# A scan loop's order of work: own columns behind the low-rank part, and one key block split in two halves

### Which function is being tuned?

```python
h = rms_norm(x, g_norm) * (1 + scale) + shift
proj = h @ w_in                                   # D_MODEL 1024, SEQ 2048
qa, ka, va, ga, qb, kb, vb, gb, za, zm = split_columns(proj)
log_alpha = log_sigmoid(za @ w_alpha + b_alpha) / 16        # za has 16 columns
# gated linear attention, by chunks of 64 tokens:
cum = cumsum(log_alpha); total = cum[:, :, -1]
k_dec = kb * exp(total - cum); kv = k_dec^T vb
state = exp(total) * state + kv;  o = qb @ state
...
out = x + gate * ((sigmoid(zm_a) * (ya @ w_br_a) + sigmoid(zm_b) * (yb @ w_br_b)) @ w_out)
return rms_norm(out, final_norm_g)
```

### What does the change do?

TensorE's key block 9 is computed in two halves, the second behind the logits of pair 3. On VectorE `own_scaled` and `own_low` move from the end of step p to step p+1, behind `low_rank`; only the last parts' `own_low` stays where it was in step 7. On ScalarE the h_hi copies move likewise, behind `log_terms` and ahead of `log_decay_high`.

```diff
             rms_rows()
-            scan_step(4, lambda: keys(9), lambda: None)
+            scan_step(4, lambda: keys(9, range(0, 4)), lambda: keys(9, range(4, KB)))
             for p in range(5, PAIRS):
                 scan_step(p, lambda: keys(2 * p), lambda: keys(2 * p + 1))
...
                 low_rank(p - 1)
                 if p > OWN:
                     w_low(2)
                     w_low(3)
+                else:
+                    own_scaled(OWN_PARTS.get(p - 1, ()))
+                    own_low(OWN_PARTS.get(p - 2, ()))
                 if 2 * p + 2 < BLOCKS:
                     cols_low(2 * p + 2)
...
                 if p + 1 < OWN:
                     rms_pair(p + 1)
-                own_scaled(OWN_PARTS.get(p, ()))
-                if p < OWN:
-                    own_low(OWN_PARTS.get(p - 1, ()))
...
                 log_terms(p - 1)
+                for k in OWN_PARTS.get(p - 1, ()):
+                    act.wait_ge(h_scaled, k + 1)
+                    A(h_hi[:, k, :], h_raw[:, k, :], ACT.Identity, bias=shift[:, k:k + 1]).then_inc(h_hi_ready, 1)
                 log_decay_high(p - 1)
...
                     seed_pair(p + 1)
-                for k in OWN_PARTS.get(p, ()):
-                    act.wait_ge(h_scaled, k + 1)
-                    A(h_hi[:, k, :], h_raw[:, k, :], ACT.Identity, bias=shift[:, k:k + 1]).then_inc(h_hi_ready, 1)
```

### Where does the old version spend its time?

One profiled execution on the slowest core, in us unless ns is written; L12 is line 12 of the kernel. 1 busy time (PEld: TensorE's weight loads), 2 busy tenths in 40 slices (PEclk: granted clock), 3 DMA queues, 4 the chain that ended last, 5 costly groups with the idle time before them and its releaser, 6 DMA issues.

```text
span 343.1 us, 5170 instructions; the slowest of 8 cores (337.9 to 343.1 us)
## 1 busy us (share of the span) xinstructions
PE 306.8 (89%) x1990; PEld 258.7 (75%) x1990; DVE 220.7 (64%) x460; ACT 169.1 (49%) x317; POOL 27.0 (8%) x31
## 2 busy tenths in 40 slices
PE   4076979999989999999999899899999999799991
PEld 3075968676756666668997678788899999799791
DVE  2749976854597898954665865728665514655834
ACT  4316139956375564634534665425635625534412
POOL 0000000000000000000001011100000000556132
PEclk9555899999999999999999989999999999999998
DMA  7999999659775897000706520077062496375103
GB/s 211 327 320 318 323 342 334 217 158 299 221 228 168 213 308 274 2 1 3 232 19 241 143 104 0 2 246 235 13 241 70 188 285 230 154 246 182 63 2 122
DMA packets 17420, 62.48 MB, mean 182 GB/s; under 512 B 1986, under 2 KB 2676, under 8 KB 17140
## 3 DMA queue, kind: packets, MB, share of 16 engines
q1 hardware_dynamic: 16836, 60.78, 53.2%
q10 hardware_dynamic: 560, 1.38, 1.5%
HBM read 61.10 MB, written 1.05 MB: 181 GB/s over the span
## 4 chain that ended last, share of the span: by engine, by line
PE 63%; DVE 16%; DMA 7%; ACT 7%; issue 3%; POOL 2%; SPq 1%; POOLq 0%; DVEq 0%; ACTq 0%
PE bank L541 16%; PE bank L543 15%; PE bank L542 15%; PE bank L650 8%; DMA ada_scale<-in_ada_t 6%; DVE w_lo L1170 4%; DMA w_raw<-in_w_panels 2%; ACT w_hi L1538 1%; DVE ada_scale L995 1%; PE bank L633 1%; PE bank L587 1%; DVE gate_tiles L995 1%; DVE xt_lo L1039 1%; ACT squares L1514 1%; POOL m_lo L517 1%
## 5 line engine op out<-in xcount | busy, mean ns | idle before, releaser
L1170 DVE TENSOR_TENSOR w_lo<-w_raw,w_hi 128x1024 fp32r<-128x1024 f32 x52 | 63.1, 1243 | 42.3 <-ACT w_hi L1538 42.2
L1538 ACT ACTIVATE w_hi<-w_raw 128x1024 fp32r<-128x1024 f32 x52 | 53.2, 1052 | 7.8 <-DMA w_raw<-in_w_panels 7.6
L541 PE MATMUL bank<-h_hi,w_hi 128*128 128x256 f32 (+1 forms) x192 | 56.3, 293 | 0.1
L543 PE MATMUL bank<-h_hi,w_lo 128*128 128x256 f32 (+1 forms) x192 | 54.7, 285 | 0.0
L542 PE MATMUL bank<-h_lo,w_hi 128*128 128x256 f32 (+1 forms) x192 | 54.7, 285 | 0.0
L541 PEld LDWEIGHTS bank<-h_hi,w_hi 128*128 128x128 f32 x192 | 36.7, 191 | 1.1 <-issue 0.8
L542 PEld LDWEIGHTS bank<-h_lo,w_hi 128*128 128x128 f32 x192 | 36.7, 191 | 0.3 <-issue 0.2
L543 PEld LDWEIGHTS bank<-h_hi,w_lo 128*128 128x128 f32 x192 | 36.7, 191 | 0.0
L541 PE MATMUL bank<-wkz_hi,xt_hi 128*128 128x272 f32 x96 | 30.8, 321 | 4.1 <-DVE wkz_lo L1012 3.6
L543 PE MATMUL bank<-wkz_hi,xt_lo 128*128 128x272 f32 x96 | 29.8, 311 | 0.0
L542 PE MATMUL bank<-wkz_lo,xt_hi 128*128 128x272 f32 x96 | 29.8, 310 | 0.0
(11 more groups left out here) (247 smaller groups left out, 671.6 us busy)
## 6 DMA issues: line engine op xcount, KB each, us to landing
w_raw<-in_w_panels SPq DMA_DIRECT2D x52, 512.0 KB, 6.3
xt_raw<-in_x_cols SPq DMA_DIRECT2D x12, 512.0 KB, 11.3
xr_raw<-in_x_rows SPq DMA_DIRECT2D x12, 512.0 KB, 9.0
gate_tiles<-in_ada_t SPq DMA_DIRECT2D x8, 512.0 KB, 7.5
ada_shift<-in_ada_t SPq DMA_DIRECT2D x3, 1024.0 KB, 18.2
ada_scale<-in_ada_t SPq DMA_DIRECT2D x2, 1024.0 KB, 14.9
xt_raw_more<-in_x_cols SPq DMA_DIRECT2D x4, 512.0 KB, 6.6
h_raw<-in_x_own SPq DMA_DIRECT2D x1, 1280.0 KB, 7.6
```

What stands on the lines that cost most here:

```text
L541: mm(o, a_hi, b_hi, start=start, stop=False)
L543: return mm(o, a_lo, b_hi, start=False, stop=stop)
L1170: V.tensor_tensor(w_lo[:, r], w_raw[:, r], w_hi[:, r].bitcast(F32), ALU.subtract).then_inc(w_ready, 1)
L1538: A(w_hi[:, q % RING], w_raw[:, q % RING], ACT.Copy).then_inc(w_hi_ready, 1)
```

### How long did it take before?

| what | before |
|---|---|
| time, median of 3 runs | 345.01 us (343.83 to 345.53) |
| profiled execution: its own time | 345.01 us |
| its span, slowest core (2) / fastest core (7) | 343.1 / 337.9 us |
| TensorE matmuls busy, core 2 | 306.8 us, 89% |
| VectorE busy / ScalarE busy | 64% / 49% |
| chain that ended last: PE / DVE / ACT | 63% / 16% / 7% |
| granted TensorE clock, 100.48 to 146.00 us | 1.00 |
| TensorE (PE) busy, 100.48 to 115.88 us (step 5) | 15.02 of 15.40 us |
| PE busy, 115.88 to 130.90 us (step 6) | 14.38 of 15.02 us |
| PE busy, 130.90 to 146.00 us (step 7) | 15.10 of 15.10 us |

### What happened to the run time?

New time over old: 0.988, so faster.

| what | before | after |
|---|---|---|
| time, median (4 runs each, taken side by side) | 344.42 us (343.07 to 345.53) | 340.45 us (339.39 to 341.46) |
| ratio after / before, 95% interval | | 0.988 (0.984 to 0.9919) |
| profiled execution: its own time | 345.01 us | 339.48 us |
| its span, slowest core / fastest core | 343.1 / 337.9 us | 337.7 / 334.5 us |
| TensorE waits listed between 90 and 185 us | 2.0 us | none |

What follows compares the result with a forecast made beforehand. TensorE was taken to bound the scan, so only its waits could be won: 1.1 + 0.3 + 0.6 = 2.0 us, less 0.2 us, so 345.0 - 1.8 = 343.2 us, with a range of 341.4 to 345.2 us.

Steps and rivals of the forecast that it cites:

- What bounds the scan: Scan steps 4 to 7: TensorE runs almost without a gap at full granted clock, so only its waits can be won.
- The 0.2 us that steps 6 and 7 were to give back: Steps 6 and 7 of the scan: 0.2 us taken off the 2.0 us gain for what they may give back.
- The split of key block 9: Step 4: pair 3's logits, logarithms, la and la_lo come about 1.5 us earlier, so the 1.1 us wait should vanish.
- The moved own columns: Steps 5 and 6: zaT finishes over 2 us earlier, removing 0.6 us; la_lo comes earlier, removing 0.3 us in step 5.
- Just in time: Step 6: la_lo comes just in time for the decay sums, against more than 1 us ahead of need in step 5.
- the feared 4.0 us of ScalarE's h_hi copies ahead of la_hi: Three steps: if all 4.0 us delayed the decay sums, net 2.0 us slower, 347.0 us; slower by over 0.5%: chance 0.10.
- 1.1 + 0.3 + 0.6 = 2.0 us: Steps 4, 5 and 6: the three waits of TensorE from the waits view, all won, sum to 2.0 us.
- the later waits of TensorE follow its own work and move with it: TensorE's later waits: they follow its own work and move with it; no gain or loss was counted for them.

### Why was the prediction wrong?

The forecast was 343.2 us, 1.8 us faster; measured was 340.45 beside 344.42 us. The direction was right, and the forecast gain was less than half of the measured one. Of the 2.75 us between 343.2 and 340.45, 0.6 us is the starting point (345.0 us was taken for the kernel before, 344.42 was measured beside the change), 0.7 us the scan and 0.8 us the clock, both on the mean core; the last 0.7 us is not told apart from scatter of the slowest core.

**What bounds the scan.** The prediction said that TensorE bounds steps 4 to 7 of the scan and that only its waits can be won. For the scan that held: after the change steps 5, 6 and 7 take 14.70 us each on all cores, the same as step 7, which had no wait, took before. The 0.2 us that steps 6 and 7 were to give back did not come.

**The split of key block 9** was to bring the logits 1.5 us earlier and so take away a wait of 1.1 us in step 4. Step 4 became 1.16 us shorter on 5 of 8 cores. On the others VectorE then waited for a gate tile that had not landed, up to 0.97 us in that profile (1.35 us in a second one); this wait stands between the low-rank part and la in VectorE's order, and the prediction had not counted it. With the split alone, step 4 gained 0.8 us on the mean core.

**The moved own columns** were to take away 0.3 us in step 5 and 0.6 us in step 6. With the move alone, these steps gained 0.67 and 0.87 us on every core. The mechanism was as told: zaT moved ahead of h_raw and h_lo, la_lo ended 1.5 us ahead of the sums in step 5 (108.73 and 110.19 us) and 0.07 us ahead in step 6 (124.82 and 124.89). "Just in time" was right, and the feared 4.0 us of ScalarE's h_hi copies ahead of la_hi cost nothing: both steps came down to 14.70 us.

**The first term that failed** is the sum "1.1 + 0.3 + 0.6 = 2.0 us", with 0.2 us taken off. It took the waits view's idle times as the loss. From start to start of the same matmuls, the loss was 1.16 + 0.67 + 0.87 = 2.70 us, of which the change won 2.5 us on the mean core, the gate tiles taking the rest. Of the missing 0.7 us, 0.35 us stood ahead of step 5's logits, with no idle time on a matmul at all; only their weight load showed 0.92 us of waiting for zaT. The rest is that idle time is counted from a modelled end of the matmul before: 0.06 to 0.24 us at each wait.

**The second step that failed** is "the later waits of TensorE follow its own work and move with it". The waits did, but not the clock. In the kernel before 13 of 16 profiled cores fell to 1.2 GHz for some 3 us behind the attention's waits, with the change 4 of 16, and a core with the fall takes 47.9 instead of 46.4 us there: 0.8 us on the mean core. What decides it is where the attention comes in time. All changes of a core's clock lie on one even grid, and in eight profiles of six kernels the attention stretch began 0.79 to 1.00 or 0.00 to 0.367 of a step behind a grid point on all 39 cores that fell, and 0.368 to 0.75 behind one on the 25 others. By an estimate from these records, the 16 profiled cores of the kernel before, moved 2.5 to 2.7 us earlier, would have 2 or 3 falls. The Trainium skill, "TensorE: Matmul & The Clock Gate", section "Part 1: The HAM clock gate (the 'warmup' mystery)", describes two levels of 1.2 and 2.4 GHz and a gate whose changes depend on where in its own free-running time the matmuls fall. The traces agree in both.

**The main cause of the measured outcome** is the waits of TensorE taken out of steps 4 to 6: 2.5 us of the 3.4 us by which the mean core became shorter. 0.8 us more came with the clock behind the attention's waits, which fell on fewer cores because the attention came 2.5 to 2.7 us earlier, and about 0.1 us isn't told apart from scatter. The time of the slowest core fell by 4.0 us (ratio 0.988, and 0.9883 when repeated), somewhat more than the mean core; that difference is within the intervals. With the change kept and 2.65 us of matmuls done twice behind the scan's waits, the kernel was as slow as before (ratio 1.0001, 0.9948 to 1.0054), and 5 of 8 cores fell. That run fits a clock term that comes and goes with the attention's place in time; by itself it does not prove that more was lost than the 2.65 us of work.

### What carries over to other kernels?

Size a wait of TensorE from start to start of the same matmuls, against a step that has no wait, and look at the weight loads as well: the idle time in front of a matmul was too small at each of the waits here. When a chain is made earlier, look through the engines' program order for whatever stands in it and ends on a DMA, as here the gate tiles. And where an idle time of TensorE like the attention's 1.7 us lies behind the change, expect a term of one clock fall (1.5 us here) per core in either direction, and widen the range by it. It is no reward for being earlier in itself: with the own columns' move alone the attention came 1.5 us earlier, and the clock still fell on 6 of 8 cores.

### What was not expected of the hardware?

A fall of the clock that costs 1.5 us came on 13 of 16 cores in one program and on 4 of 16 in another whose code in that stretch is the same, behind the same idle time of 1.7 us; with 2.65 us of dense work added ahead it came on 5 of 8. Whether it came was set by where the attention stretch began on the even grid of its core's clock changes, on 64 of 64 cores. None of the scan's idle times, of 0.3 to 2.1 us, brought a fall. And the stretches between waits were alike on all cores to some hundredths of a microsecond (15.37, 15.57, 14.70 us), while the slowest core's whole time lay anywhere from 342.4 to 347.2 us in 26 runs of one kernel: the mean over cores settled what the medians left open.
